# Copies of x moved ahead of the GLU stages, and a conv scratch with four rows side by side

## The diff under test

The scratch becomes 32 rows of four channel groups side by side. The write places each group at its columns; a shifted read takes one run from each row, across the group borders (the last columns of a group then hold the first ones of the next, or are left unwritten, and no tap reads them). The copies of x leave the rounds: those of the first half are issued together after its last transposes of q, those of the second half after the seventeenth k and v tile, in both cases ahead of the GLU stage.

```diff
-    scr = nc.dram_tensor("scr", [2, 128, HW], BF16, kind="Internal").ap()
+    scr = nc.dram_tensor("scr", [2, 32, 4 * HW], BF16, kind="Internal").ap()
...
+            def residual(s):
+
+                for c in range((NJ, NJ - 1)[s]):
+                    r0 = s * SUP + c * 128
+                    e.dma_start(out=out_d[r0:r0 + 128, :], in_=x_ext[r0 + HALO:r0 + HALO + 128, :]).then_inc(l_cp, 16)
...
-                    e.dma_start(out=scr[c % 2], in_=hglu[c % 2]).then_inc(l_scr[c % 2], 16)
+                    e.dma_start(out=scr[c % 2].rearrange("p (g n) -> g p n", g=4), in_=hglu[c % 2]).then_inc(l_scr[c % 2], 16)
...
                     for i in range(4):
-                        e.dma_start(out=rs[32 * i:32 * (i + 1), :, 0:HW - i],
-                                    in_=scr[c % 2].rearrange("(g p) n -> p g n", p=32)[:, :, i:HW]).then_inc(l_rs, 16)
+                        e.dma_start(out=rs[32 * i:32 * (i + 1), :, :].rearrange("p g n -> p (g n)")[:, 0:4 * HW - i],
+                                    in_=scr[c % 2][:, i:4 * HW]).then_inc(l_rs, 16)
                     weights_turn(s, 2 * c + 1)
-                    if c < (NJ if s + 1 < NSUP else NJ - 1):
-                        r0 = s * SUP + c * 128
-                        e.dma_start(out=out_d[r0:r0 + 128, :], in_=x_ext[r0 + HALO:r0 + HALO + 128, :]).then_inc(l_cp, 16)
...
                     first_half_qkv()
+                    residual(0)
                 else:
                     second_half_qkv()
+                    e.wait_ge(m_kv, 17)
+                    residual(1)
                 glu_attention(s)
```

## The program it belongs to

```python
h = rms_norm(x, pre_norm_g)
q, k, v, g_attn, glu_val, glu_gate, g_conv = split(h @ w_in + b_in)
attn = sliding_window_attention(rope(q), rope(k), v, sinks) * silu(g_attn)
h2 = glu_val * sigmoid(glu_gate)                       # 1024 channels
h2 = causal_depthwise_conv(h2, w_dw, 31 taps) + b_dw
conv = (silu(layer_norm(h2)) @ w_pw + b_pw) * silu(g_conv)
out = x + rms_norm(concat([attn, conv]) @ w_out + b_out, post_norm_g)
```

## The kernel as it stood

| | before |
|---|---|
| time, median of 3 runs | 1055.35 us (1054.12 to 1072.1) |
| the profiled execution | 1051.74 us; span of its slowest core (core 5) 1050.2 us |
| spans of cores 0 to 7 | 1045.6, 1039.7, 1043.5, 1037.5, 1035.7, 1050.2, 1040.5, 1048.8 us |
| TensorE (PE) busy | 1005.3 us, 96% |
| VectorE, ScalarE, GpSimd busy | 51%, 37%, 20% |
| copies of x to the output | 15 DMAs, median 12.0 us from issue to landing |
| shifted reads of the scratch | 64 DMAs, median 3.8, 4.8, 5.8 and 6.7 us for shifts 0 to 3 |

### Its profile

One profiled execution on the slowest core, in us unless ns is written; L12 is line 12 of the kernel. 1 busy time (PEld: TensorE's weight loads), 2 busy tenths in 40 slices (PEclk: granted clock), 3 DMA queues, 4 the chain that ended last, 5 costly groups with the idle time before them and its releaser, 6 DMA issues.

```text
span 1050.2 us, 17881 instructions; the slowest of 8 cores (1035.7 to 1050.2 us)
## 1 busy us (share of the span) xinstructions
PE 1005.3 (96%) x6682; PEld 532.7 (51%) x6682; DVE 534.3 (51%) x921; ACT 383.8 (37%) x999; POOL 214.1 (20%) x216
## 2 busy tenths in 40 slices
PE   5899999999899999999999999999999999999996
PEld 3785445555455444444444744456566544444443
DVE  5475203567658294257545640045787729433334
ACT  4441113554545352055311212255655635302112
POOL 1170000344436300000000000013464440000000
PEclk9899999999989999999999999999999999999999
DMA  9977544699998989977599413368889976983444
GB/s 229 267 128 126 100 81 81 147 185 179 160 211 165 205 164 161 229 183 193 96 144 186 81 20 71 72 145 156 216 186 202 211 169 140 188 170 61 81 70 111
DMA packets 68405, 156.73 MB, mean 149 GB/s; under 512 B 45681, under 2 KB 46065, under 8 KB 57969
## 3 DMA queue, kind: packets, MB, share of 16 engines
q0 software_dynamic: 8928, 80.74, 45.0%
q1 hardware_dynamic: 59394, 74.85, 28.6%
HBM read 188.99 MB, written 36.83 MB: 215 GB/s over the span
## 4 chain that ended last, share of the span: by engine, by line
PE 81%; DMA 9%; DVE 4%; ACT 2%; issue 1%; SPq 1%; POOL 1%; DVEq 0%; ACTq 0%; POOLq 0%
PE psum L663 17%; PE psum L582 11%; PE psum L494 11%; PE psum L511 9%; PE psum L516 9%; PE psum L387 5%; PE psum L528 5%; DMA arena<-x_ext 4%; PE psum L634 3%; DMA arena<-w_out 3%; PE psum L366 2%; PE psum L447 2%; PE psum L384 2%; PE psum L562 1%; DMA arena<-scr 1%; PE psum L545 1%
## 5 line engine op out<-in xcount | busy, mean ns | idle before, releaser
L663 PE MATMUL psum<-arena 128*128 128x512 bf16 x1024 | 222.6, 379 | 0.0
L663 PEld LDWEIGHTS psum<-arena 128*128 128x128 bf16 x1024 | 99.9, 98 | 118.9
L511 PE MATMUL psum<-arena 128*128 128x352 bf16 (+1 forms) x768 | 122.7, 314 | 0.0
L516 PE MATMUL psum<-arena 128*128 128x352 bf16 (+1 forms) x768 | 120.7, 310 | 0.0
L582 PE MATMUL psum<-arena 128*128 128x512 bf16 x512 | 111.5, 379 | 0.0
L494 PE MATMUL psum<-arena 128*128 128x512 bf16 x512 | 111.0, 379 | 0.0
L782 ACT ACTIVATE arena<-psum,arena 128x128 f32<-128x128 f32 x256 | 91.1, 380 | 29.2 <-DVE arena L1063 29.2
L511 PEld LDWEIGHTS psum<-arena 128*128 128x128 bf16 x768 | 73.1, 99 | 42.4 <-issue 6.7
L1055 DVE COPY_PREDICATED psum<-arena,psum 128x1024 f32<-128x1024 uint16 x32 | 38.7, 1209 | 109.8 <-PE psum L545 109.8
L516 PEld LDWEIGHTS psum<-arena 128*128 128x128 bf16 x768 | 75.1, 98 | 37.8
L1181 DVE TENSOR_TENSOR arena<-psum,arena 128x512 f32<-128x512 f32 x64 | 43.5, 688 | 82.9 <-PE psum L663 71.7
(11 more groups left out here) (132 smaller groups left out, 1217.7 us busy)
## 6 DMA issues: line engine op xcount, KB each, us to landing
arena<-w_in POOLq DMA_DIRECT2D x12, 2048.0 KB, 16.0
arena<-x_ext SPq DMA_DIRECT2D x18, 1024.0 KB, 11.7
arena<-w_in POOLq DMA_DIRECT2D x15, 1024.0 KB, 9.9
out<-arena POOLq DMA_DIRECT2D x15, 1024.0 KB, 8.6
arena<-w_out POOLq DMA_DIRECT2D x6, 2048.0 KB, 21.5
scr<-arena SPq DMA_DIRECT2D x16, 264.0 KB, 3.9
arena<-scr SPq DMA_DIRECT2D x16, 264.0 KB, 3.8
arena<-scr SPq DMA_DIRECT2D x16, 263.8 KB, 4.8
```

Of the source, the lines that this page charges most:

```text
L511: mm = e.matmul(out=bank[bv][:, 0:n], lhsT=wbuf[:, k, o:o + 128], rhs=XT[s][:, k, st:st + n], start=(k == 0), stop=(k == 15))
L516: mm = e.matmul(out=bank[bg][:, 0:n], lhsT=wbuf[:, k, o + 128:o + 256], rhs=XT[s][:, k, st:st + n], start=(k == 0), stop=(k == 15))
L663: mm = e.matmul(out=bank[b], lhsT=MIX[:, k, j * 128:(j + 1) * 128], rhs=rhs[:, k, :], start=(k == 0), stop=(k == 15))
```

## Timing with the edit

Slower: a run takes 2.3% more time than it did.

The kernel became slower: 1077.65 us median (1074.78 to 1078.28) against 1054.73 us (four runs by now), a ratio of 1.0229 with a 95% interval of 1.0185 to 1.0273. The loss is clear of noise; whether it is more or less than 2% is not settled. The chip has a second, slower state that comes and goes with any kernel, and all ratios leave out the runs that fell into it (here one of 1072.1 us before). In the profiled executions the slowest core is core 5 both times, 1050.2 us before and 1076.7 us after.

The account below looks back on a forecast made before the run. TensorE was taken as the bound. Removing some 10 us puts the slowest core near 1040 us, but others reach 1043.5, so the end gains 7 to 9 us; with added copies mostly hidden, 1046 us, range 1037 to 1060.

Parts of the forecast that it names:

- The wait of the taps will go.: First GLU stage, slowest core: moving the copies off the shifted reads' SyncE queue removes the taps' 7.3 us wait.
- the 10 us that had been counted: First GLU stage, slowest core: the taps' wait cost 7.3 us idle plus about 2.8 us of lost clock.
- 8.4 MB of copies need about 34 us of all DMA engines.: First gate stage: added copies need about 34 us, from the hardware queue's 300 us for 74.85 MB.
- What is left over runs into the GLU stage and is mostly hidden.: First half: 60 us of transfers in 56 us of stage; first transposed GLU weights are wanted only after two rounds.
- The rival, two stops of 5 to 8 us and 1065 us,: First gate stage: copies halve the loads' rate, TensorE stops twice, clock drops; no own chance, slower by over 2% 0.06.
- The longer runs of the shifted reads bring nothing more.: GLU stages, conv taps: longer read runs gain nothing more, since the taps have slack once the copies are away.
- In the second half the copies start where the engines are almost idle.: Second half: the moved copies start where the DMA engines are almost idle; no size given.

## Looking back

### Why the prediction was wrong

The prediction was 1046 us, a small gain; the kernel took 1077.65 us. **Main cause:** in the first half the eight copies (8.4 MB) and the two weight loads of the gate stage, 2 MB each, need more transfer time than the stage has, and the copies, in 64 KB packets, were ahead of the load that TensorE needs next. That load landed in 53.8 us instead of 16, and TensorE stood 19 to 25.5 us. With the copies moved alone, and the scratch as before, the kernel took 1076.32 us, a ratio of 1.022; that is the loss.

- *"The wait of the taps will go."* Right for the copies: with them moved alone no core's taps waited, while in the whole change, with its slower scratch write, 3.4 us were left in that stage on the slowest core. With the copies alone the first GLU stage on core 5 (the slowest before) went from 167.8 to 160.9 us. Of the 10 us that had been counted, 6.9 came back there; the stage takes 158.4 to 160.1 us on the five cores that had no such wait before the change, and after TensorE's stop for the load it took 159.9 to 161.6 us. In the 34 us that hold this stop the granted clock was 0.60.
- *"8.4 MB of copies need about 34 us of all DMA engines."* The term that failed first. It took the mean rate of the hardware queue, 249 GB/s, for copies from DRAM to DRAM. Beside a load the copies moved 3.74 MB in 75.0% of the engines' time over 28 us, 178 GB/s, which makes 47 us; with nothing beside them, in the second half, they moved 164 GB/s, which makes 51. With 13 us for each load that is 73 to 77 us, an estimate, in a stage of 56. The rate of the mixture says the same: 150 to 171 GB/s, whatever the packets, so 12.6 MB need 74 to 84 us. That the amount was too large was shown by halving it: with rows of 4 KB and the old scratch, eight copies ahead made the taps wait 5.9 to 17.7 us in the first round on every core, and with four copies ahead neither the gate stage nor the taps of the first four rounds waited for a transfer.
- *"What is left over runs into the GLU stage and is mostly hidden."* The step that set the sign. It took for granted that the copies would be what is left over. But all eight were issued at 117 us and the load for the GLU stage at 142 us; in its first 13 us the load moved 0.07 MB beside 2.03 MB of copies, where it had moved 2.03 MB before the change, and over 28 us it had 28% of the engines' time. With the copies cut into 32 KB runs the wait for the load fell to 8.3 to 9.5 us, with 4 KB rows to 2.9 us at most. With the 4 KB rows the left-over was the copies', and it was still not hidden: the transposes and the scratch write of the first round stand behind the copies in SyncE's queue, and the taps waited 6 to 18 us (ratio 1.0132 with the new scratch, 1.011 with the old).
- *The rival, two stops of 5 to 8 us and 1065 us,* had the right place and the wrong split. The load that was under way 3 us before the copies landed in 19.4 us and cost nothing; the one behind them took the whole stop.
- *"The longer runs of the shifted reads bring nothing more."* The reads land in about their old time, but the write was overlooked. Its access pattern now begins with a dimension of 4, and it runs on 4 of the 16 engines: one took 6.2 us where one took 2.1 before, and with the new scratch alone SyncE waited 77.4 us for the sixteen in place of 38.0. The new scratch alone made the kernel slower by 0.56% (0.36 to 0.75%). In the whole change this is covered: the whole change (1.0229) and the copies alone (1.022) cannot be told apart, with intervals of 1.0185 to 1.0273 and 1.017 to 1.027.
- *"In the second half the copies start where the engines are almost idle."* Right, but not free: the gates there waited 0.3 to 2.1 us for a load on every core, where none had waited before.

The Trainium skill, page "DMA: Bandwidth & Descriptors", section "Queues, rings and completion order", says that a DMA engine goes round the queues that have work and takes a whole packet, there a group of descriptors, from one before it turns to the next. The trace agrees in kind: beside copies in pieces of 64, 32 and 4 KB the load moved 1.05, 1.77 and 2.10 MB in the same 28 us. It does not show even turns: beside any of the three the load, issued between 139.1 and 142.4 us, moved nothing until 148 us.

What stays open: why the load first moves nothing beside copies of any piece size; the copies' full price, since no run left them out; whether four copies would also fit in 64 KB packets; whether eight copies issued behind the last load of the stage would be free; and part of the slowest core's time in the run with 32 KB runs, whose part behind the first GLU stage was 5 to 10 us longer than on the other cores.

### What to carry to other kernels

Before bulk transfers are moved into a quiet stage, sum the engine time of all that the stage must move, with the rate of the same kind of transfer (here DRAM to DRAM, 164 to 178 GB/s) and not a queue's mean, and ask which transfer will be the one left over. A transfer that is issued early and needed late must not stand, in large packets, in front of one that is issued late and needed soon; issue less of it (here four of the eight copies ahead brought the kernel back to 1055.04 us, its old time), or issue it behind, which no run here tried. When a DMA's access pattern is rearranged, look at its outermost dimension: here 4 in place of 128 cost three quarters of the engines.

### What the runs showed of the hardware

- A contiguous 1 MB copy from DRAM to DRAM went as sixteen packets of 65.6 KB, and each held an engine for 5.9 us, an estimate (75.0% of 16 engines x 28 us, by 57 packets); a load's 16 KB packet took 1.97 us beside them (28.2%, by 64).
- Copies from DRAM to DRAM with nothing beside them on the core moved 3.15 MB in 19 us with the engines full, 164 GB/s; the hardware queue's mean over the kernel before was 249 GB/s of engine time.
- A weight load issued behind eight queued copies moved nothing until 148 us, with pieces of 64, 32 and 4 KB alike; without the copies it moved 0.79 MB from 142 to 148 us.
- The size of the packets changed who waited, and hardly what was moved: 4.80, 4.44 and 4.50 MB in the same 28 us of the gate stage with pieces of 64, 32 and 4 KB (and 4.21 MB in the other run with 64 KB).
- A 264 KB write whose pattern begins with a dimension of 4 ended with 4 closing packets, kept 0.2 of the engines busy and took 6.2 us; with 128 outermost it had 16 closing packets and took 2.1 us. The Trainium skill, page "DMA: Bandwidth & Descriptors", section "Why a DMA increments its semaphore by 16 and not by 1", has the rule: the number of engines is the largest, up to 16, that divides the slowest dimensions of both patterns. The trace agrees, with 4 engines for a dimension of 4.
